# Input projections of three of four mixers moved from a stage of their own into the interleaved mixer schedule

## The chip, the cores and the metric

The program runs on the 8 cores of one Trainium2 chip. Every core does the same work on its own share of the batch: one prompt sequence and 16 short sample sequences. The cores exchange nothing. The metric is the device time of the slowest core in microseconds (us).

## The reference, cut to what matters

Two layers. Each projects the activations `h` (1024 features per token) by one matrix `w_in` of 3864 columns, and splits the result among four mixers A, B, C and D:

```python
proj = h @ w_in
(a_q, a_k, a_v, a_beta, a_alpha, a_gate, b_q, b_f, b_i, b_gate,
 c_q, c_k, c_v, c_lr, c_gate, d_q, d_k, d_v, d_gate) = jnp.split(proj, ...)
conv_out = silu(causal conv of width 4 over a_q, a_k, a_v)
s_a, o_a = _segmented(_delta_chunk, ...)     # A: gated delta rule, q and k l2-normed
b_k = (1.0 - lbh) * jax.nn.sigmoid(-z)       # B: gated recurrence, z = b_f
s_b, o_b = _segmented(_gla_chunk, s_hgrn, (silu(b_q), b_k, b_i, log1p(-b_k)))
s_c, o_c = _segmented(_gla_chunk, s_gla,  (c_q, c_k, c_v, log_sigmoid(c_lr @ gla_wg + b) / 16))
s_d, o_d = _segmented(_gla_chunk, s_ret,  (rope(d_q), rope(d_k), d_v, fixed decay))
o = concat(norm(o_m) * silu(gate_m) for m in A, B, C, D) @ w_out
x = _layer_norm(ALPHA * x + o, ...)
x = _layer_norm(ALPHA * x + (silu(x @ w_gate) * (x @ w_up)) @ w_down, ...)
```

`_gla_chunk` and `_delta_chunk` are recurrences over blocks of 64 tokens. A's has a triangular solve in every block. Mixer A doesn't read what is projected for B, C and D; each mixer reads only its own columns.

## The kernel before

**Tiles and passes.** Tokens go in tiles of 256 (features on the partitions, tokens along the free dimension). There are 8 full tiles and a ninth of 128 tokens, half of them sample tokens with states of their own. Each tile goes through both layers; one tile in one layer is called a pass here, so there are 16 full passes and two half ones. All of a pass stands in the program in one order, and every engine takes its instructions in that order; the class `Tracker` adds the semaphore waits (a tile or PSUM bank is written when its readers are done, and read when its writer is).

**A pass** has these parts: the input projection; the mixers; the output projection (`sb_oT,sb_slab`); layer norm 1; the feed-forward network; layer norm 2. Weights were cast to bf16 once, at the start, into the DRAM tensor `wslab`, by DMAs on POOL's queue in the order in which they are used; each pass reads them again in slabs of 256 columns into four SBUF buffers (`sb_slab`), on SP's queue.

**The input projection** goes over the 16 entries of `SLABS`. A slab holds two channels of 128 columns (aq0, aq1, ak0, ..., dg1), 32 channels in all (one of 8 columns, one of 16). A channel is 8 matmuls of 256 columns (`ps<-sb_xTb,sb_slab`) into one PSUM bank, out of a ring of six (`st6`), and then what its kind asks for: a copy (`aq`, `ak`, `av`, `cq`, `ck`), Silu on ACT (`bq` and the gates `ag`, `bg`, `cg`, `dg`), Exp on ACT, three operations on DVE with a RECIPROCAL among them, and Ln on ACT (`bf`), two masked copies into `sb_bdt` by ACT and DVE, four small matmuls with the constant `I2` and a copy into `vpair` (`bi`, `cv`, `dv`: `ps<-sb_c,sb_bdt` and `sb_vpB`, `sb_vpC`, `sb_vpD`), or a matmul with `rot` and three DVE operations (`dq`, `dk`). Silu is in another table of ACT than Exp and Ln.

**The mixers** are two Python generators, `gen_A` and `gen_G`, which a loop takes in turn:

```python
_gens = [gen_A(), gen_G()]
while _gens:
    for g_ in list(_gens):
        try:
            next(g_)
        except StopIteration:
            _gens.remove(g_)
```

What one does up to a `yield` is a step. The order of the program is A's step 1, G's step 1, A's step 2, and so on; when one has ended, the other goes on alone. In a full pass `gen_A` has 72 steps:

- steps 1 to 6: the convolution of cb[0] to cb[5] (four DVE operations, then Silu on ACT)
- steps 7 to 10: l2 norms (square on DVE, a matmul `ps<-sb_fm,sb_c`, then one operation on DVE, Ln and Exp on ACT, one on DVE); step 11: decay and beta from `sb_ba`, a serial chain on four partitions
- steps 12 to 29: head pair 0. 12 makes `vpair` (`ps<-sb_c,sb_bdt`); 13 to 16 are the chunk steps, each with some ten small matmuls from `sb_rowx`, `sb_ebl`, `sb_kTbd`; 17 and 18 make the decay masks on ACT and DVE; 19 to 28 solve the triangular system (`ps<-sb_bdt`), 29 makes `kpair`. Steps 30 to 47: the same for pair 1
- steps 48 to 71: the recurrence, eight blocks of three steps, of which each waits for the one before (`sb_kTbd`, `sb_TT`, `sb_att`, `sb_bdq`, `sb_kp`); 72 does nothing

`gen_G` has 18 steps each for B, C and D (8 of preparation: scan, Exp, masks, matmuls `sb_bdqG,sb_bdt`; 10 of states: `sb_vp*,sb_kpG` and `sb_vp*,sb_attG`), an empty one, and 8 of `head_norm` for all three (`sb_nstatG`, then six slots, each two DVE operations, four matmuls `ps<-sb_c,sb_bdt`, one DVE operation): 63 steps. Its PSUM banks are the ring `G` (banks 5 and 6). After both, `head_norm` does A's two slots alone, and the output projection follows.

## Time and profile before

| | |
|---|---|
| median of the runs shown | 8509.68 us (2 runs, 8492.88 to 8526.48) |
| the profiled execution | 8543.16 us; span of its slowest core, core 3: 8542.1 us |
| spans of the other cores | 8482.5 to 8525.9 us |
| one full pass, layer 1 of tile 4: start of its projection to start of its output projection | 4344.68 to 4656.47 us |
| TensorE (PE) busy over the span | 5525.8 us, 65% |
| mean granted TensorE clock, core 3 | 0.670 |

The passes repeat: the output projections of layer 0 start 924 to 945 us apart from tile 1 to tile 7. One full pass therefore stands for fourteen. Tile 0 is different because its weights are still being cast, and tile 8 because it is half as wide and carries the sample states. The engines' busy times alone don't say what ends the time: no engine is busy for more than 65%.

### The profile page before, as it was taken

To read this page: it belongs to the slowest core of one execution; us is meant where nothing else is said; L and a number is where in the kernel's file an instruction comes from. 1 tells how busy PE (TensorE), PEld (TensorE's weight loads), DVE (VectorE), ACT (ScalarE), POOL (GpSimd) and SP (SyncE) were. 2 spreads that over 40 slices of the span, in tenths; PEclk is the share of its full clock that TensorE was granted. 3 is DMA by queue.
4 is the path that set the end of the run, shared out by engine and by line. 5 is a ranking of instruction groups with operands and counts; after the bars stand their busy time and mean duration, and the time that the engine had idled before them with its cause. 6 is when DMAs were issued, how large, how long until landed. Compare 5 with 4: busy or idle time off the path is not lost.

```text
span 8542.1 us, 109013 instructions; the slowest of 8 cores (8482.5 to 8542.1 us)
## 1 busy us (share of the span) xinstructions
PE 5525.8 (65%) x31440; PEld 4566.2 (53%) x31440; DVE 2978.7 (35%) x7529; ACT 1861.6 (22%) x4248; POOL 104.6 (1%) x120
## 2 busy tenths in 40 slices
PE   4757667675767676765767676767767576765554
PEld 3636556564646465654656565645656464653433
DVE  2414333333433243433333242433333343324243
ACT  2112121212131221212121222222121312121111
POOL 1110000000000000000000000000000000000000
PEclk7676766667675767665666657676766667665656
DMA  9991211212030303021130303031212103031413
GB/s 136 107 170 29 86 54 61 69 48 92 10 119 1 118 23 104 26 82 59 36 94 10 127 4 122 8 102 39 91 39 78 63 11 119 11 118 29 135 26 107
DMA packets 351701, 589.31 MB, mean 69 GB/s; under 512 B 128546, under 2 KB 212918, under 8 KB 351116
## 3 DMA queue, kind: packets, MB, share of 16 engines
q1 hardware_dynamic: 218188, 527.70, 19.7%
q0 software_dynamic: 132928, 54.63, 7.6%
q8 instruction: 266, 4.36, 0.2%
q14 instruction: 319, 2.61, 0.1%
HBM read 620.12 MB, written 71.39 MB: 81 GB/s over the span
## 4 chain that ended last, share of the span: by engine, by line
PE 56%; DVE 17%; DMA 9%; ACT 9%; issue 8%; DVEq 1%; ACTq 0%; SPq 0%
PE ps L135 55%; DMA sb_slab<-wslab 6%; DVE sb_fm L155 4%; DVE sb_bdt L164 2%; ACT sb_fm L152 2%; PE ps L139 1%; ACT L152 1%; ACT sb_bdt L152 1%; DVE sb_fm L171 1%; DMA sb_o_allG<-xp 1%; ACT sb_xT L152 1%; ACT sb_x1T L152 1%; DVE sb_bdt L155 1%; DVEq L61 1%; DVE sb_fm L186 1%
## 5 line engine op out<-in xcount | busy, mean ns | idle before, releaser
L135 PE MATMUL ps<-sb_x1Tb,sb_slab 128*128 128x256 bf16 (+1 forms) x6336 | 786.2, 290 | 405.5 <-ACT sb_x1Tb L152 292.1
L135 PE MATMUL ps<-sb_c,sb_bdt 128*128 128x64 f32 x2176 | 487.0, 397 | 730.8 <-DVE sb_bdt L164 551.2
L135 PEld LDWEIGHTS ps<-sb_x1Tb,sb_slab 128*128 128x128 bf16 x6336 | 631.0, 106 | 562.5 <-issue 456.4
L135 PEld LDWEIGHTS ps<-sb_c,sb_bdt 128*128 128x128 f32 x2176 | 443.9, 302 | 813.0 <-issue 813.0
L135 PE MATMUL ps<-sb_xTb,sb_slab 128*128 128x256 bf16 (+3 forms) x4608 | 708.3, 326 | 247.9 <-ACT sb_xTb L152 202.0
L135 PEld LDWEIGHTS ps<-sb_xTb,sb_slab 128*128 128x128 bf16 (+1 forms) x4608 | 529.6, 122 | 406.0 <-issue 281.9
L135 PE MATMUL ps<-sb_bdt 128*128 128x128 f32 x3808 | 566.6, 309 | 62.6 <-ACT sb_bdt L175 53.5
L135 PEld LDWEIGHTS ps<-sb_bdt 128*128 128x128 f32 x3808 | 526.5, 220 | 99.1 <-issue 95.0
L135 PE MATMUL ps<-sb_fm,sb_c 128*128 128x256 f32 (+1 forms) x1008 | 313.8, 451 | 362.7 <-DVE sb_fm L155 218.4
L175 ACT COPY sb_bdt<-ps 128x512 f32<-128x512 f32 (+1 forms) x405 | 218.5, 540 | 1247.5 <-PE ps L135 1221.2
L135 PEld LDWEIGHTS ps<-sb_fm,sb_c 128*128 128x128 f32 x1008 | 204.4, 226 | 435.0 <-issue 416.0
L135 PE MATMUL ps<-sb_fm,sb_slab 128*128 128x256 bf16 (+1 forms) x3168 | 382.5, 284 | 78.1 <-DMA sb_slab<-wslab 72.5
L152 ACT ACTIVATE sb_fm<-ps 128x256 f32<-128x256 f32 (+1 forms) x666 | 241.9, 373 | 871.5 <-PE ps L135 863.4
L155 DVE TENSOR_TENSOR sb_fm<-ps,sb_fm 128x256 bf16<-128x256 f32 (+1 forms) x396 | 162.4, 410 | 771.3 <-PE ps L135 765.5
L135 PEld LDWEIGHTS ps<-sb_fm,sb_slab 128*128 128x128 bf16 x3168 | 310.0, 104 | 147.8 <-issue 99.9
L152 ACT ACT_TABLE_LOAD x217 | 278.4, 1283 | 275.6 <-PE ps L135 132.2
L135 PE MATMUL ps<-sb_c,sb_rowx 4*128 4x1 f32 (+1 forms) x1088 | 271.0, 358 | 88.9 <-DVE sb_rowx L155 88.9
L135 PEld LDWEIGHTS ps<-sb_c,sb_rowx 4*128 4x128 f32 x1088 | 255.6, 320 | 105.3 <-issue 99.7
L152 ACT ACTIVATE sb_fm<-sb_fm 128x256 f32<-128x256 f32 (+1 forms) x576 | 214.3, 402 | 420.6 <-DVE sb_fm L164 120.1
L175 ACT COPY sb_sm<-ps 128x64 f32<-128x64 f32 x272 | 57.8, 213 | 957.4 <-PE ps L135 926.3
L155 DVE TENSOR_TENSOR sb_bdt<-ps,sb_bdt 128x512 f32<-128x512 f32 (+2 forms) x225 | 137.3, 610 | 346.1 <-PE ps L135 344.8
L135 PE MATMUL ps<-sb_bdqG,sb_bdt 128*128 128x128 f32 x816 | 145.1, 333 | 112.8 <-DVE sb_bdt L171 112.8
(234 smaller groups left out, 8139.7 us busy)
## 6 DMA issues: line engine op xcount, KB each, us to landing
sb_slab<-wslab SPq DMA_DIRECT2D x720, 512.0 KB, 4.4
sb_slab<-wslab SPq DMA_DIRECT2D x288, 352.0 KB, 3.8
wslab<-w_in POOLq DMA_DIRECT2D x28, 512.0 KB, 64.1
wslab<-w_g POOLq DMA_DIRECT2D x22, 512.0 KB, 98.6
wslab<-w_u POOLq DMA_DIRECT2D x22, 512.0 KB, 101.8
wslab<-w_d POOLq DMA_DIRECT2D x32, 352.0 KB, 53.3
sb_o_allG<-xp SPq DMA_DIRECT2D x15, 512.0 KB, 4.0
y_p<-sb_o_allG SPq DMA_DIRECT2D x15, 512.0 KB, 2.6
```

The lines of the kernel that those rows point to most:

```text
L61: self.eng[e].wait_ge(sem, val)
L135: return self.op("pe", lambda e: e.matmul(out, lhsT, rhs, start=start, stop=stop), [lhsT, rhs], [out])
L139: return self.op("pe", lambda e: e.transpose(out, in_, ident), [in_, ident], [out])
L152: return self.op("act", lambda e: e.activation(out, in_, func, **kw), rd, [out])
L155: return self.op(eng, lambda e: e.tensor_tensor(out, in0, in1, op), [in0, in1], [out])
L164: return self.op(eng, lambda e: e.tensor_scalar(out, in0, s1, None, op0), rd, [out])
L171: return self.op("dve", lambda e: e.scalar_tensor_tensor(out, in0, scalar, in1, op0, op1), rd, [out])
L175: return self.op(eng, lambda e: e.copy(out, in_), [in_], [out])
L186: return self.op("dve", lambda e: e.reciprocal(out, in_), [in_], [out])
```

## The change

The projection's loop body becomes a generator `stageA(slab_list, inter)` with a `yield` after every channel. Before the mixers only `SLABS[0:4]` is run to its end: aq0 to av1, aba and ag0, 8 channels. The other 24 go into `gen_G`, ahead of the preparation of the mixer that needs them: SLABS 4 to 8 (ag1, bq0, bq1, bf0, bf1, bi0, bi1, bg0, bg1, cq: 10 steps) before B, 9 to 11 (ck, cv0, cv1, clr, cg0, cg1: 6 steps) before C, 12 to 15 (dq0, dq1, dk0, dk1, dv0, dv1, dg0, dg1: 8 steps) before D. There they use the bank ring `G` instead of `st6` and `prep`, and the temporaries `tmpG` (six) and `next_bdtG` (two). `gen_G` has 87 steps now; `gen_A` is as it was. No arithmetic is changed.

```diff
-                for (c0, c1, chs) in SLABS:
-                    w = c1 - c0
-                    sv = load_slab("in", l, c0, 8, w)
-                    for (name, cc, cw) in chs:
-                        b = bank("st6")
...
+                def stageA(slab_list, inter):
+                    bk = (lambda: bank("G")) if inter else (lambda: bank("st6"))
+                    bkp = (lambda: bank("G")) if inter else (lambda: bank("prep"))
+                    tm = tmpG if inter else tmp
+                    vbf = next_bdtG if inter else next_bdt
+                    for (c0, c1, chs) in slab_list:
+                        w = c1 - c0
+                        sv = load_slab("in", l, c0, 8, w)
+                        for (name, cc, cw) in chs:
+                            b = bk()
...
+                            elif kind in ("bi", "cv", "dv"):
...
+                                vb = vbf()
...
+                                pb = bkp()
+                                for c in range(nch):
+                                    T.matmul(pb[:, c * 64:(c + 1) * 64], vb[:, c, :], I2)
...
+                            yield
+
+                for _ in stageA(SLABS[0:4], False):
+                    pass
...
                 def gen_G():
                     for m in ("B", "C", "D"):
                         mi = MIX.index(m)
+                        for _ in stageA(SLABS[{"B": 4, "C": 9, "D": 12}[m]:{"B": 9, "C": 12, "D": 16}[m]], True):
+                            yield
                         for pr in range(2):
```

What this moves is seen at three places of a full pass.

ACT's queue, convolution and l2 norms, before. With buffer numbers: sb_fm9, sb_fm10 and sb_fm11 are results of A's convolution (Silu), sb_fm34 to sb_fm36 and sb_eblc1 belong to B's preparation (Exp), `sb_fm39<-sb_fm39 x2` is Ln and Exp of an l2 norm.

```order
L152 ACTIVATE sb_fm9<-sb_fm40 128x256
L175 COPY sb_kpG0<-ps6 128x512
L152 ACTIVATE sb_fm10<-sb_fm39 128x256
L152 ACTIVATE sb_fm34<-sb_fm33 128x256
L152 ACTIVATE sb_fm35<-sb_fm33 128x256
L152 ACTIVATE sb_fm36<-sb_fm36 128x256
L152 ACTIVATE sb_eblc1<-sb_fm33 128x4
L152 ACTIVATE sb_fm11<-sb_fm40 128x256
L152 ACTIVATE sb_fm39<-sb_fm39 128x256 x2
L175 COPY sb_kpG1<-ps6 128x512
L152 ACTIVATE sb_fm40<-sb_fm40 128x256 x2
L152 ACTIVATE sb_fm39<-sb_fm39 128x256 x2
```

The same place after: sb_fm34<-ps5 and sb_fm25 are Exp and Ln of bf1, sb_fm14 and sb_fm15 are the gates bg0 and bg1 (Silu).

```order
L152 ACTIVATE sb_fm10<-sb_fm39 128x256
L152 ACTIVATE sb_fm34<-ps5 128x256
L152 ACTIVATE sb_fm25<-sb_fm34 128x256
L152 ACTIVATE sb_fm11<-sb_fm40 128x256
L152 ACTIVATE sb_bdt9<-ps6,sb_c128 128x4x64
L175 COPY sb_vpB0<-ps5 128x256
L152 ACTIVATE sb_bdt10<-ps6,sb_c128 128x4x64
L175 COPY sb_vpB1<-ps5 128x256
L152 ACTIVATE sb_fm39<-sb_fm39 128x256 x2
L152 ACTIVATE sb_fm14<-ps6 128x256
L152 ACTIVATE sb_fm40<-sb_fm40 128x256 x2
L152 ACTIVATE sb_fm15<-ps5 128x256
```

B's preparation has left this place and B's channels have come: a Silu of a gate now stands between the Ln and Exp of one l2 norm and those of the next.

PE's queue, chunk steps of head pair 1, before. The rows of `sb_vpC,sb_attG` are C's state steps.

```order
L135 MATMUL ps<-sb_vpC,sb_attG 128x64
L135 MATMUL ps<-sb_Sch,sb_bdqG 128x64
L135 MATMUL ps<-sb_vpC,sb_attG 128x64
L135 MATMUL ps<-sb_Sch,sb_bdqG 128x64
L135 MATMUL ps<-sb_c,sb_rowx 128x1 x3
L135 MATMUL ps<-sb_ebl,sb_c 128x1
L135 MATMUL ps<-sb_rowx,sb_c 128x128
L135 MATMUL ps<-sb_c,sb_rowx 128x128
L135 MATMUL ps<-sb_kTbd 128x128
L135 MATMUL ps<-sb_bdq,sb_kTbd 128x128
L135 MATMUL ps<-sb_rowx,sb_c 128x128
L135 MATMUL ps<-sb_vpC,sb_kpG 128x64 x8
```

The same place after.

```order
L135 MATMUL ps<-sb_rowx,sb_c 128x128
L135 MATMUL ps<-sb_xTb,sb_slab 128x256 x8
L135 MATMUL ps<-sb_c,sb_bdt 128x64 x4
L135 MATMUL ps<-sb_c,sb_rowx 128x1 x3
L135 MATMUL ps<-sb_ebl,sb_c 128x1
L135 MATMUL ps<-sb_rowx,sb_c 128x128
L135 MATMUL ps<-sb_c,sb_rowx 128x128
L135 MATMUL ps<-sb_kTbd 128x128
L135 MATMUL ps<-sb_bdq,sb_kTbd 128x128
L135 MATMUL ps<-sb_rowx,sb_c 128x128
L135 MATMUL ps<-sb_xTb,sb_slab 16x256 x8
L135 MATMUL ps<-sb_lrT,sb_wgc 128x256
```

Between the chunk steps of pair 1 stand the channels of C, cv1 and clr here, where before stood C's states.

PE's queue, the end of a pass, before: the last steps of A's recurrence, then A's norm and the output projection (`sb_oT`).

```order
L135 MATMUL ps<-sb_Sp1A,sb_kTbd 128x64
L135 MATMUL ps<-sb_sm,sb_TT 128x64
L135 MATMUL ps<-sb_sm,sb_att 128x64
L135 MATMUL ps<-sb_Sp1A,sb_bdq 128x64
L135 MATMUL ps<-sb_sm,sb_kp 128x64
L135 MATMUL ps<-sb_Sp1A,sb_kTbd 128x64
L135 MATMUL ps<-sb_sm,sb_TT 128x64
L135 MATMUL ps<-sb_sm,sb_att 128x64
L135 MATMUL ps<-sb_Sp1A,sb_bdq 128x64
L135 MATMUL ps<-sb_sm,sb_kp 128x64
L135 MATMUL ps<-sb_c,sb_bdt 128x64 x8
L135 MATMUL ps<-sb_oT,sb_slab 128x256 x64
```

The end of a pass after. The last row of A's recurrence (`sb_sm,sb_kp`) stands eight rows above the first of these.

```order
L135 MATMUL ps<-sb_Sch,sb_bdqG 128x64
L135 MATMUL ps<-sb_vpD,sb_kpG 128x64 x4
L135 MATMUL ps<-sb_vpD,sb_attG 128x64
L135 MATMUL ps<-sb_Sp1D,sb_bdqG 128x64
L135 MATMUL ps<-sb_vpD,sb_attG 128x64
L135 MATMUL ps<-sb_Sch,sb_bdqG 128x64
L135 MATMUL ps<-sb_vpD,sb_attG 128x64
L135 MATMUL ps<-sb_Sch,sb_bdqG 128x64
L135 MATMUL ps<-sb_vpD,sb_attG 128x64
L135 MATMUL ps<-sb_Sch,sb_bdqG 128x64
L135 MATMUL ps<-sb_c,sb_bdt 128x64 x32
L135 MATMUL ps<-sb_oT,sb_slab 128x256 x64
```

Before, all of `gen_G` had ended almost three blocks before the end of the recurrence (its six norm slots stand among the blocks); now D's state steps from the output of head pair 0 on and all six slots of the norm follow behind the recurrence, alone. The row of 32 is eight slots of four matmuls, G's six and A's two.

## Rows read from the trace of the kernel before

**Rows 1.** The page's first part: span and busy time of each engine.

```profile
span 8542.1 us, 109013 instructions; the slowest of 8 cores (8482.5 to 8542.1 us)
PE 5525.8 (65%) x31440; PEld 4566.2 (53%) x31440; DVE 2978.7 (35%) x7529; ACT 1861.6 (22%) x4248; POOL 104.6 (1%) x120
```

**Rows 2.** Busy time by stretch of one pass: stretch, its length, engines, PEclk, DMA.

```profile
4355.00:4417.00 62.00, 43.29 (x255) 32.56 (x253) 18.61 (x39) 18.83 (x37) 0.00 (x0) 0.70 0.34 107
4417.00:4464.00 47.00, 12.88 (x44) 9.37 (x43) 26.49 (x69) 19.60 (x40) 0.00 (x0) 0.50 0.04 12
4464.00:4518.00 54.00, 50.90 (x281) 46.84 (x281) 19.69 (x43) 11.71 (x26) 0.00 (x0) 0.66 0.00 1
4518.00:4576.00 58.00, 53.16 (x279) 49.48 (x280) 23.95 (x56) 11.01 (x25) 0.00 (x0) 0.63 0.00 1
4576.00:4646.00 70.00, 41.20 (x172) 37.24 (x169) 24.83 (x73) 4.50 (x20) 0.00 (x0) 0.51 0.00 1
```

**Rows 3.** PE's timeline: projection at both clock levels, and what ended waits before it.

```profile
4371.26 1.92 PE L135 MATMUL ps<-sb_xTb,sb_slab 128*128 128x256 bf16 x8
4397.98 1.23 PE L135 MATMUL ps<-sb_xTb,sb_slab 128*128 128x256 bf16 x8
4399.81 0.78 PE L135 MATMUL ps<-sb_fm,sb_c 128*128 128x256 f32 x2 [0.61 <-ACT sb_fm L175]
4411.73 1.89 PE L135 MATMUL ps<-sb_c,sb_bdt 128*128 128x64 f32 x8 [1.31 <-DVE sb_bdt L164]
```

**Rows 4.** ACT's table loads: all of them, and two in the timeline of the l2 norms.

```profile
L152 ACT ACT_TABLE_LOAD x217 | 278.4, 1283 | 275.6 <-PE ps L135 132.2 <-DVE sb_bdt L164 74.0 <-DVE sb_fm L164 33.1
4436.96 1.28 ACT L152 ACT_TABLE_LOAD   x1 [1.82 <-DVE sb_fm L164]
4438.26 0.93 ACT L152 ACTIVATE sb_fm<-sb_fm 128x256 f32<-128x256 f32 x2
```

**Rows 5.** DVE's timeline: a channel bf, and one convolution (its last three operations).

```profile
4365.76 1.75 DVE L186 RECIPROCAL sb_fm<-sb_fm 128x256 f32<-128x256 f32 x1
4411.96 1.67 DVE L171 SCALAR_TENSOR_TENSOR sb_fm<-sb_fm,sb_pp 128x256 f32<-128x256 f32 x3
```

**Rows 6.** PE's timeline: step 11 of A, head pairs, end of the pass.

```profile
4453.15 1.01 PE L135 MATMUL ps<-sb_ba,sb_c 8*4 8x256 f32 x2
4463.92 1.94 PE L135 MATMUL ps<-sb_c,sb_bdt 128*128 128x64 f32 x8 [9.76 <-ACT sb_bdt L152]
4517.98 1.08 PE L135 MATMUL ps<-sb_c,sb_bdt 128*128 128x64 f32 x8 [0.51 <-DVE sb_TT L155]
4552.84 8.66 PE L135 MATMUL ps<-sb_bdt 128*128 128x128 f32 x48 [0.82 <-ACT sb_bdt L175]
4576.23 0.38 PE L135 MATMUL ps<-sb_Sp1A,sb_kTbd 128*128 128x64 f32 x2
4583.77 1.91 PE L135 MATMUL ps<-sb_vpD,sb_kpG 128*128 128x64 f32 x8
4635.86 0.63 PE L135 MATMUL ps<-sb_Sp1A,sb_kTbd 128*128 128x64 f32 x2
4640.66 0.63 PE L135 MATMUL ps<-sb_Sp1A,sb_kTbd 128*128 128x64 f32 x2
4650.40 1.94 PE L135 MATMUL ps<-sb_c,sb_bdt 128*128 128x64 f32 x8 [4.73 <-DVE sb_bdt L164]
4653.79 1.94 PE L135 MATMUL ps<-sb_c,sb_bdt 128*128 128x64 f32 x8 [1.46 <-DVE sb_bdt L164]
4656.47 10.28 PE L135 MATMUL ps<-sb_oT,sb_slab 128*128 128x256 bf16 x64 [0.74 <-DVE sb_oT L171]
```

**Rows 7.** DVE's timeline: the norm of gen_G, its first operation and its first slot.

```profile
4597.82 0.68 DVE L790 TENSOR_REDUCE sb_nstatG<-sb_o_allG 128x8 f32<-128x512 f32 x1
4607.86 0.81 DVE L164 TENSOR_SCALAR sb_bdt<-sb_o_allG,sb_c 128x256 f32<-128x256 f32 x2
```

**Rows 8.** The chain that ended last, in tile 0: waits for weight slabs.

```profile
452.50 11.50 DMA sb_slab<-wslab
```

More of the change, by code:

```diff
@@ L717, in build_program @@
-                if dbg == "proj" and l == 0 and ti in (0, 8):
-                    o_ = 0 if ti == 0 else 2048
-                    T.dma(dbg_d[:, o_ + 0:o_ + nt], qk[("B", "q")][0][:, 0:nt])
-                    T.dma(dbg_d[:, o_ + 256:o_ + 256 + nt], qk[("B", "k")][1][:, 0:nt])
-                    T.dma(dbg_d[:, o_ + 512:o_ + 512 + nt], qk[("B", "g")][1][:, 0:nt])
-                    T.dma(dbg_d[:, o_ + 768:o_ + 768 + nt], qk[("C", "g")][0][:, 0:nt])
-                    T.dma(dbg_d[:, o_ + 1024:o_ + 1024 + nt], qk[("D", "q")][1][:, 0:nt])
-                    T.dma(dbg_d[:, o_ + 1280:o_ + 1280 + nt], qk[("D", "k")][0][:, 0:nt])
-                    T.dma(dbg_d[:, o_ + 1536:o_ + 1536 + 256], vpair[("B", 1)][:].rearrange("p c v -> p (c v)"))
-                    T.dma(dbg_d[:, o_ + 1792:o_ + 1792 + nt], xT[:, 3, 0:nt])
```

133 lines of the change are left out of this document (64 added, 69 removed).

## Prediction

> **What bounds the kernel now.** I began with the page: no engine is busy for more than 65% of the 8542.1 us [rows 1]. So the time is set by waits, stretch by stretch, and the passes repeat. I took one, layer 1 of tile 4, and read its busy time by stretch [rows 2]; the reader should look at PE's share in each. The channels that the change moves fill 4355 to 4417: PE is busy for 43.3 of 62 us. Then convolution and l2 norms, 4417 to 4464: 12.9 of 47, at a clock of 0.50. Pairs 0 and 1 are bound by PE: 50.9 of 54 and 53.2 of 58 us. The recurrence, 4576 to 4646: 41.2 of 70. Last, the timelines of PE and DVE show why PE waits where it does [rows 3 to 7]: one operation on another engine that the next matmul needs. The change offers 62 us of work to the 34 us of idle PE in the first stretch of the mixers and the 29 us in the recurrence. Whether it fills them depends on the order in every queue, so I walked the new order of a pass, with the durations of these rows.
>
> **1. Start to pair 0.** Before, PE reaches pair 0 at 4463.9 [rows 6], 109.3 us after aba and ag0 end (4354.6; the stretch boundary at 4355 is taken there). After, A's steps begin at 4354.6.
> - Convolution, 6 steps of about 2.1 us of DVE (0.35 and then 1.67 us for the last three operations [rows 5]), 12.6 us. Between them stand two bf, each Exp, then 2.7 us on DVE with a RECIPROCAL of 1.75 [rows 5], which holds the next convolution: 5.4 us. ACT changes its table four times, of 1.28 us [rows 4], of which three hold DVE or are held by it, and bi0 waits for the last: with the Exps and waits some 8.5 us. Sum: 26.5 us.
> - bi0 and bi1: each matmuls, two masked copies, then the four matmuls with `I2` at 1.9 us [rows 3]; step 7's square and matmul between them. To the end of bi1: 8.5 us.
> - Three l2 norms. ACT loads the table before Ln (1.28, then 0.93 for Ln and Exp [rows 4]), DVE 0.8, the norm's matmul 1.2; the gate's eight matmuls at 1.7 to 1.9 [rows 3], load and Silu 1.7. cq needs no load. 8 us for each of the two that follow a gate, since the queues let none of it overlap: the next Ln stands behind the Silu in ACT's queue, and the gate's matmuls behind the norm's in PE's. The first is 3.5 us, as it follows bi1. 19.5 us.
> - The rest of the last norm with cq's matmuls, 2.6, and step 11: from its matmul to pair 0 there are 10.8 us now (4453.15 to 4463.92 [rows 6]). 13.4 us. Then B's first preparation step stands ahead of step 12's copies: 3.3 us.
>
> That is 71 us, **38 us less**. B's ten channels are nearly hidden, but B's preparation and three of its state steps are pushed on.
>
> A count supports this part. The order of ACT's functions, with Silu in one table and Exp and Ln in another, gives 217 changes before, just what the trace has [rows 4], and 289 after: four more in each pass, 5.1 us of ACT by 1283 ns.
>
> On this the Trainium skill goes further: the page "ScalarE: Activation LUTs", What ACT_TABLE_LOAD costs, puts a drain of about 1380 ns on top of the 1283 of each switch. The trace doesn't show it: the Exp starts 1.30 us after the load does [rows 4]. By that rule the four more would be 10.7 us of a pass and the sum below would be some 80 us higher.
>
> **2. Pair 0**, 54.1 us (4463.9 to 4518.0 [rows 6]). B's states and C's preparation leave, B's preparation and all its states come, and ck. By PE that is +2; the masks wait for three more DVE operations, but the chunk steps have less beside them. 53.5 us, **0**.
>
> **3. Pair 1**, 58.2 us (4518.0 to 4576.2), bound by PE. To the solve it takes 34.9 (4517.98 to 4552.84 [rows 6]), of which 12 are C's states (by the starts of PE's rows there; its slow 64-column matmuls of 8 rows are 1.9 us, as D's at 4583.77 [rows 6]). Now C's channels stand there: cv0 and cv1 at 1.7 + 1.3 of wait + 1.9, clr at 3.7, cg0 and cg1 at 1.7: 17. They don't cover the masks: colsb's copy stands behind cg1's Silu, and the Exp needs a table load, so PE idles some 7 us where C's states were. 48. The solve then takes 26 instead of 23.4, with C's preparation and first states. 74 us, **16 more**.
>
> **4. Recurrence**, 69.4 us now (4576.2 to 4645.6), with D's states and the norm inside. One block alone is 4.8 us (4635.86 to 4640.66 [rows 6]), and its three steps leave PE 2.6 idle. After: five steps with C's states, 14; eight with D's channels, 27 (each rope channel 1.7 + 0.6 of wait [rows 3] + 1.0, dv as cv above, and A's own matmuls; 32 at the low clock, 21 at the high, so the middle); eight with D's preparation, 23, where A's small operations queue behind its scans, masks and Exps; four with D's first states, 6. 70 us, **0 or 1 more**.
>
> **5. Behind the recurrence.** Now there is only A's norm: 4645.6 to 4656.5, 10.9 us. After, D's remaining states (twice 3.4 of PE, once 1.9, and a scan) come first: 9.3 (the 1.9 is the row at 4583.77 [rows 6]). Then the norm, 10.0 us from its first reduction to its first slot (4597.82 to 4607.86 [rows 7]) plus two masked copies 0.8; six slots at 3.4 (4650.40 to 4653.79 [rows 6]), 20.4; then A's as now, 10.8. In the trace all six slots stand among recurrence steps that wait anyway. 51 us, **40 more**.
>
> Sum: −38 + 0 + 16 + 1 + 40 = **+18 to +19**; I take 17.5, since the clock may be high for part of C's channels. SP's queue keeps its order in full passes; four slab buffers are loaded as before. In tile 0 feed-forward waits for weights being cast, 11.5 us a slab [rows 8], and hides the loss: 0. In tile 8, I add 20 us a pass: the same tail, in part at half width, and slab loads of C and D that now stand behind B's and C's state stores in SP's queue. This queue isn't in the rows; from 0 (all prefetched) to 40, and I take the middle. Total 14 × 17.5 + 2 × 20 = **285 us**. The profiled execution would go from 8543 to 8828; against the median of the runs, which is 33 us lower, **8795 us, +3.4%**.
>
> **Rivals.**
> - *It fills the gaps (faster).* The two idle stretches hold 63 us, the moved work 43 of PE. If ACT and DVE keep up, part 1 gains 50 instead of 38 (12 more), pair 1 costs 6 instead of 16 (10 more), and D's channels hide in the recurrence's waits (8 more). From +17.5 that leaves −12.5 a pass: 8509.7 − 14 × 12.5 = 8335 us. For it: PE idles 63 us. Against it: the order in ACT's queue in part 1, and the 32 matmuls in a row at the end, which follow from the counts of steps alone (87 against 72). 0.13. The Trainium skill argues this way (page "Perfetto Trace Analysis", Optimization Strategy: regimes with different busiest engines may gain from being interleaved); the rows agree that the regimes differ, by 43.3 of 62 against 12.9 of 47, but don't show that PE's work can be reached past the waits.
> - *The clock pays the loss (no change).* The granted clock is 0.50 in the stretch of l2 norms, 0.51 in the recurrence, 0.70 in the projection [rows 2], and eight matmuls take 1.92 us at the low and 1.23 at the high level [rows 3]. If bf16 channels among the chunk and recurrence steps lift it to the high level, chunk steps and states, some 60 us of PE in parts 3 and 4, shrink by up to a quarter: −13 a pass. +4 × 14 + 30: 8595 us. For it: in the solve, where matmuls are dense, it does rise. Against it: in the chunk steps PE is busy for over nine tenths and the clock of the stretch is still only 0.66. 0.24. The page "TensorE: Matmul & The Clock Gate", What's actually happening, has activity releasing the throttle, which favours this case; the chunk steps show that being busy isn't enough.
> - *Two banks and late slabs (slower still).* The moved channels share two PSUM banks with gen_G's states instead of six; if a channel's matmuls wait for the copy of the one before the last in the recurrence too, 24 channels × 0.4 us, and if A's steps lose more to D's preparation (+3), a pass is +30: 8509.7 + 420 + 60 = 8990. 0.10.
> - *The gaps close and B's channels cost nothing, but C's and D's behave as I say* ends near +6 a pass, 8600, and is counted with no change.
>
> **How the numbers follow.** My forecast, +9 to +26 a pass, has 0.53. A measurement of this kernel tells about 2% from no change. Slower by over 2% (above 8680): 0.53 and 0.10, 0.63. Within 2%: 0.24. Faster: 0.13. The range takes the forecast's own bounds and the clock case, and a little of the rest: 8500 to 8930.
>
> **What would show it.** In the profile after: 289 table loads; between A's last recurrence matmul and the output projection some 50 us with eight slots at 3.4; 68 to 74 us from ag0 to pair 0 and 70 to 78 for pair 1. I am wrong if the tail is under 35 us, if the clock in the recurrence is above 0.7, or if PE's waits for ACT in the l2 norms are short because the chain runs in less than 6 us.

## The result and the profile after

The changed kernel is slower: 8751.1 us median (8713.6 to 8805.6, 11 runs) against 8495.2 us (8474.2 to 8607.0, 10 runs) of the kernel before, run beside it. The ratio is 1.029, 95% interval 1.026 to 1.032. The forecast was 8795 us and slower by over 2%.

Page of the profiled execution after, span and engines, then one group of matmuls and the table loads. These answer to [rows 1] and [rows 4].

```profile
span 8749.0 us, 109392 instructions; the slowest of 8 cores (8680.7 to 8749.0 us)
PE 5414.8 (62%) x31440; PEld 4428.1 (51%) x31440; DVE 2992.7 (34%) x7529; ACT 1947.4 (22%) x4320; POOL 104.6 (1%) x120
...
L135 PE MATMUL ps<-sb_c,sb_bdt 128*128 128x64 f32 x2176 | 473.6, 388 | 1024.3 <-DVE sb_bdt L164 558.8
...
L152 ACT ACT_TABLE_LOAD x289 | 370.8, 1283 | 555.8 <-PE ps L135 377.7
```

PE is busy for 111 us less in a span that is 207 us longer, so the loss is waiting. There are 289 table loads, as counted in advance. The matmuls `ps<-sb_c,sb_bdt` have 1024 us of idle time ahead of them, where they had 731 before: the norm's slots are among these.

Busy time by stretch of the same pass as in [rows 2] (layer 1 of tile 4, now 4402 to 4723). The stretches are the projection ahead of the mixers, A's steps up to head pair 0, pair 0, pair 1, the recurrence and what follows it. Columns: stretch and length, PE, PEld, DVE, ACT, POOL, PEclk, DMA share, GB/s.

```profile
4402.00:4412.00 10.00, 9.91 (x67) 7.59 (x68) 0.91 (x3) 2.30 (x7) 0.00 (x0) 0.75 0.41 123
4412.00:4481.00 69.00, 22.43 (x106) 14.86 (x104) 29.28 (x69) 28.88 (x53) 0.00 (x0) 0.59 0.14 48
4481.00:4536.00 55.00, 50.20 (x283) 45.71 (x283) 20.17 (x45) 11.57 (x25) 0.00 (x0) 0.68 0.00 1
4536.00:4607.00 71.00, 54.64 (x309) 46.41 (x307) 22.20 (x46) 15.12 (x30) 0.00 (x0) 0.66 0.07 23
4607.00:4672.00 65.00, 43.48 (x239) 37.58 (x239) 25.46 (x78) 13.47 (x40) 0.00 (x0) 0.69 0.10 33
4672.00:4723.00 51.00, 24.82 (x107) 23.07 (x107) 21.37 (x50) 1.61 (x6) 0.00 (x0) 0.50 0.00 0
```

What the reader should see: the first 10 us are the eight channels that stay, which stood ahead of [rows 2] before (4344.7 to 4355). The 62 and 47 us that followed them have become 69. But a last stretch of 51 us is there, in which PE is busy for 24.8 us and ACT for 1.6.

PE's timeline of that pass: the four matmuls of the l2 norms, the start of pair 0, C's last wait in pair 1, and the end of the pass from the last matmul of A's recurrence. These answer to [rows 6].

```profile
4438.19 1.94 PE L135 MATMUL ps<-sb_c,sb_bdt 128*128 128x64 f32 x8 [14.21 <-DVE sb_hist L176]
4439.93 1.17 PE L135 MATMUL ps<-sb_fm,sb_c 128*128 128x256 f32 x2
...
4449.87 1.19 PE L135 MATMUL ps<-sb_fm,sb_c 128*128 128x256 f32 x2 [3.71 <-DVE sb_fm L155]
...
4457.78 1.19 PE L135 MATMUL ps<-sb_fm,sb_c 128*128 128x256 f32 x2 [5.01 <-DVE sb_fm L155]
...
4465.68 1.19 PE L135 MATMUL ps<-sb_fm,sb_c 128*128 128x256 f32 x2 [5.00 <-DVE sb_fm L155]
...
4480.90 1.94 PE L135 MATMUL ps<-sb_c,sb_bdt 128*128 128x64 f32 x8 [11.80 <-ACT sb_bdt L152]
...
4581.80 1.09 PE L139 MATMUL ps<-sb_c,sb_bdt 128*128 128x128 f32 x4 [7.97 <-DVE sb_bdt L171]
...
4671.61 0.63 PE L135 MATMUL ps<-sb_sm,sb_kp 128*128 128x64 f32 x2
4672.03 0.63 PE L135 MATMUL ps<-sb_vpD,sb_attG 128*128 128x64 f32 x2
...
4692.92 1.94 PE L135 MATMUL ps<-sb_c,sb_bdt 128*128 128x64 f32 x8 [11.26 <-DVE sb_bdt L164]
4696.60 1.94 PE L135 MATMUL ps<-sb_c,sb_bdt 128*128 128x64 f32 x8 [1.74 <-DVE sb_bdt L164]
...
4716.86 1.94 PE L135 MATMUL ps<-sb_c,sb_bdt 128*128 128x64 f32 x8 [4.72 <-DVE sb_bdt L164]
4720.26 1.94 PE L135 MATMUL ps<-sb_c,sb_bdt 128*128 128x64 f32 x8 [1.46 <-DVE sb_bdt L164]
```

The convolutions leave PE waiting for 14.21 us in one piece. The norms stand 9.9, 7.91 and 7.90 us apart; before they were 5.1 to 6.3 us apart, with steps of B but nothing of the projection between them. Behind the recurrence the eight slots of the norm follow each other with nothing but PE's wait for DVE between them.

**The anatomy of a pass.** For every kernel I read five places of PE's timeline in each full pass of tiles 1 to 7 and averaged them (13 or 14 passes). In some executions the cores of one die have a lower granted clock and take longer, so each row is one core of the die that was the shorter, and the ratios here leave such slow runs out, while the medians count every run. "Start" runs from the first projection matmul to the first chunk step of pair 0; "pair 0" and "pair 1" end where their systems are solved; the recurrence ends with its last `sb_sm,sb_kp`; the tail ends at the output projection. The last columns are the steps of `gen_G` in a full pass (`gen_A` has 72; for even_t8, the rounds of the loop that its 87 steps take) and the time from the output projection of tile 7 to that of tile 8 (layer 1).

```
kernel           core  start  pair0  pair1  recurr.  tail  |  sum   steps  tile 8
before             5   118.7   51.4   57.4    69.2   10.8  | 307.5    63    976.1
after              1    80.5   49.6   70.5    67.7   50.7  | 319.0    87   1053.0
b_only             7   114.1   48.1   58.6    70.7   21.0  | 312.6    73    990.4
c_only             2    99.8   65.7   61.7    76.1   10.9  | 314.2    69   1029.8
d_only             3    99.2   51.0   70.5    73.9   14.2  | 308.8    71    998.9
tile8_old          3    80.1   48.0   70.3    68.4   50.7  | 317.5    87    986.3
ring3              6    80.4   49.4   69.8    68.0   50.7  | 318.3    87   1049.0
order_b            7    69.1   49.0   70.2    68.9   50.7  | 307.9    87   1018.4
paired             6    71.5   62.0   67.2    73.3   27.9  | 301.9    75   1008.1
b_order            5   103.5   48.3   59.3    70.6   21.0  | 302.6    73    973.6
paired_order_t8    0    70.2   61.7   66.7    73.2   27.9  | 299.7    75    969.3
bd_paired_t8       2    83.3   53.3   74.5    76.0   17.6  | 304.7    72    977.1
mixed_t8           2    63.2   62.7   59.8    73.7   37.0  | 296.4    77    969.9
even_t8            6    69.0   65.1   66.4    85.5   17.7  | 303.6    72    973.8
```

How exact is this? after and tile8_old have the same instructions in these passes, and ring3 differs from them in banks alone: 319.0, 317.5 and 318.3. Cores of one die in one execution differ by more: 316.4 to 319.5 in after, 301.9 to 304.6 in paired. Sums that differ by less than 3 us are not apart. The tail is steadier, 50.7 and 27.9 on every one of these cores, and tile 8 less: 967 to 982 us on the die of the first row.

**The account**, for the cores of the first two rows, by the starts of their output projections. Core 5 of before has a span of 8492.1 us, core 1 of after 8717.1: +225.0 (the slowest cores: 8542.1 and 8749.0, +206.9). To layer 1 of tile 0, 923.90 and 931.21: +7.3. The 14 passes to layer 1 of tile 7, at 7401.61 and 7549.41: +140.5, 10.0 a pass. Tile 8: +76.9. Behind it: +0.3.

### The profile page after: what moved, and what is told of

Read it like the earlier page. It is cut to its first block, busy times and chain, and to the rows that moved or that the text cites. A ratio compares the mean times of both kernels' runs of the same rounds, so it can differ in the third digit from the quotient of the medians.

```text
span 8749.0 us, 109392 instructions; the slowest of 8 cores (8680.7 to 8749.0 us)
## 1 busy us (share of the span) xinstructions
PE 5414.8 (62%) x31440; PEld 4428.1 (51%) x31440; DVE 2992.7 (34%) x7529; ACT 1947.4 (22%) x4320; POOL 104.6 (1%) x120
## 4 chain that ended last, share of the span: by engine, by line
PE 54%; DVE 18%; ACT 10%; issue 9%; DMA 8%; DVEq 1%; ACTq 0%; SPq 0%
PE ps L135 52%; DMA sb_slab<-wslab 6%; DVE sb_fm L155 4%; ACT L152 2%; ACT sb_fm L152 2%; DVE sb_bdt L164 2%; DVE sb_fm L171 2%; PE ps L139 1%; ACT sb_bdt L152 1%; DVE sb_bdt L155 1%; ACT sb_xT L152 1%; DMA sb_o_allG<-xp 1%; ACT sb_x1T L152 1%; DVE sb_oT L171 1%; DVEq L61 1%
## 5 line engine op out<-in xcount | busy, mean ns | idle before, releaser
L135 PE MATMUL ps<-sb_xTb,sb_slab 128*128 128x256 bf16 (+3 forms) x4608 | 794.4, 342 | 359.0 <-ACT sb_xTb L152 202.7
L135 PEld LDWEIGHTS ps<-sb_fm,sb_slab 128*128 128x128 bf16 x3168 | 312.6, 105 | 128.6 <-issue 80.7
L139 PE MATMUL ps<-sb_c,sb_bdt 128*128 128x128 f32 x544 | 128.5, 379 | 167.4 <-DVE sb_bdt L171 167.4
L135 PE MATMUL ps<-sb_rowx,sb_c 4*128 4x128 f32 x544 | 207.2, 481 | 0.0
```

The costliest lines, as they stand in the source:

```text
L135: return self.op("pe", lambda e: e.matmul(out, lhsT, rhs, start=start, stop=stop), [lhsT, rhs], [out])
L139: return self.op("pe", lambda e: e.transpose(out, in_, ident), [in_, ident], [out])
```

## The experiments

The first four kernels split the change by mixer and by tile, with the same edit and another expression for `moved`. It is shown for b_only:

```diff
+                moved = "B"
+                CUT = {"B": (4, 9), "C": (9, 12), "D": (12, 16)}
                 for _ in stageA(SLABS[0:4], False):
                     pass
+                for m_ in "BCD":
+                    if m_ not in moved:
+                        for _ in stageA(SLABS[CUT[m_][0]:CUT[m_][1]], False):
+                            pass
...
-                        for _ in stageA(SLABS[{"B": 4, "C": 9, "D": 12}[m]:{"B": 9, "C": 12, "D": 16}[m]], True):
-                            yield
+                        if m in moved:
+                            for _ in stageA(SLABS[CUT[m][0]:CUT[m][1]], True):
+                                yield
```

**b_only: only B's ten channels are moved.**

> Only B's ten channels are moved into gen_G; C's and D's stay in the projection before the mixers, so gen_G has 73 steps against 72 of gen_A. Theory (what costs is the length of gen_G, whose norm then runs alone, and C's channels in place of C's states in pair 1): the gain ahead of pair 0 stays (38 to 40 us a pass), the tail after the recurrence falls from 51 to some 16 us, the recurrence grows to about 84, so a pass is some 20 us shorter than before: ratio to the kernel before 0.965, between 0.955 and 0.98. Rival (interleaving loses because Silu, Exp and Ln alternate in ACT's queue and two PSUM banks are shared): B's are the channels that alternate tables, so this run keeps most of the loss: ratio 1.01 to 1.03.

Measured: 8593.9 us, ratio 1.011 (1.004 to 1.017), 312.6 us a pass. The theory as I put it there fell, and the ratio is the one the rival gave. I had booked the whole 38 us gained ahead of pair 0 to B. In the table, the start gains 4.6 us by B's channels, 18.9 by C's and 19.5 by D's (the next two runs), together 43.0 against 38.2 when all move. C's and D's channels gain there simply by being gone. B's ten channels stay ahead of pair 0; they run beside the convolutions and l2 norms, and nearly all their time comes back as longer steps. The tail is 10.2 us longer with 73 steps of `gen_G` beside A's 72, and makes the loss; I had expected some 5. The recurrence takes 70.7 us where I had put 84.

**c_only: only C's six channels.**

> Only C's six channels are moved; gen_G has 69 steps. They then stand beside the solve of pair 0, where PE is busy and fast. Theory: about no change, +1 us a pass from D's preparation pushed towards the recurrence: ratio 0.995 to 1.007. Rival (any moved channel hides in PE's idle time): -13 us a pass, ratio 0.98.

Measured: 8656.6 us, ratio 1.019 (1.012 to 1.026), 314.2 us a pass. Of the 18.9 us gained at the start, 14.3 come back in pair 0, 4.3 in pair 1 and 6.9 in the recurrence: the channels stand in pair 0 here, where PE had been busy for 50.9 of 54 us [rows 2]. A pass costs 6.7 us more, tile 8 takes 54 us more, and neither was expected: the result lies above both expectations.

**d_only: only D's eight channels.**

> Only D's eight channels are moved; gen_G has 71 steps. They stand beside the solve of pair 1, and D's preparation and states go into the recurrence with the norm. Theory: 0 to +3 us a pass, ratio 1.00 to 1.01. Rival (a moved channel hides): -20 us a pass, ratio 0.97.

Measured: 8613.3 us median (8494.6 to 8631.5), too scattered for a ratio. By the trace a pass takes 308.8 us, against 307.5: −19.5 at the start, +13.1 in pair 1, +4.7 in the recurrence, +3.4 in the tail. This agrees with the theory, but 1.3 us is less than two cores of one execution can differ by.

**tile8_old: the whole change, but tile 8 in the old order** (`moved = "" if has_s else "BCD"`).

> The changed kernel, but tile 8 in the old order. Theory (in tile 8 C's and D's slab loads stand in SP's queue behind state stores): tile 8 takes 978 us again instead of 1051, 72 us less, and PE's waits for slabs in it are 38 instead of 80 us; ratio to the kernel before 1.020. Rival (tile 8 loses by its own tail as the full tiles do, 9 us a pass, and the rest is noise of one profile): 20 us less, ratio 1.027.

Measured: 8666.7 us, ratio 1.020 (1.013 to 1.026); tile 8 takes 986.3 us where the changed kernel takes 1053.0, and the kernel before 976.1 (969 to 986, 1044 to 1053 and 967 to 982 over the four cores of the table's dies). So the loss is in tile 8's own order; the run takes back all of that order, and doesn't tell SP's queue from the rest. Two rows of the waits of PE in tile 8, on the slowest cores, show what the queue does, the first of the changed kernel (7581 to 8631), the second of this one (7628 to 8601): what was waited for, us in total, times, longest.

```profile
PE ps L135 <- DMA sb_slab<-wslab: 62.5, 25, 9.9
```

```profile
PE ps L135 <- DMA sb_slab<-wslab: 31.6, 37, 3.8
```

The timeline of SP's queue, changed kernel, layer 1 of tile 8:

```profile
8365.48 0.38 SPq L118 DMA_DIRECT2D hgrn_s<-sb_Ss  x1
8369.37 0.37 SPq L118 DMA_DIRECT2D sb_Ss<-shgrn  x1
8388.90 0.38 SPq L118 DMA_DIRECT2D hgrn_s<-sb_Ss  x1
8389.37 4.01 SPq L118 DMA_DIRECT2D hgrn_p<-sb_Sp1B  x2
8394.28 2.75 SPq L118 DMA_DIRECT2D sb_slab<-wslab  x3
```

and PE's timeline at C's first channel:

```profile
8385.92 2.05 PE L135 MATMUL ps<-sb_vexp,sb_kpG 128*128 128x512 f32 x2 [1.61 <-DVE sb_vexp L155]
8397.75 1.01 PE L135 MATMUL ps<-sb_xTb,sb_slab 128*128 128x128 bf16 x8 [9.79 <-DMA sb_slab<-wslab]
```

The load of C's slab is issued at 8394.28, behind B's four state stores, of which the second waits for DVE's last result until 8388.90. SP's queue shows no wait ahead of that load but those for B's result and for B's own stores, and PE then waits 9.79 us for the data. This comes at each of the three mixers in each layer (5.14, 9.79 and 8.12 us of waits in layer 1; 5.24, 9.85 and 7.01 in layer 0). They sum to 45 us. Since tile8_old waits more for other slabs, all waits for slabs together fall by 31 us (I had 42), of the 78 that tile 8 is shorter by on these two cores. Against the kernel before the queue costs less: on the cores of the table PE waits 39.8 us for slabs in tile 8 there, 62.8 in the changed kernel.

The rest is the tail. Measured as in the table, a pass of tile 8 (mean of its two, in the kernel before and in the changed one) takes 100.4 and 75.8 us for the start, with C's and D's waits for slabs still to come; 175.8 and 170.4 from there to A's last `sb_sm,sb_kp`, with those waits inside; and 72.5 and 141.7 from there to the output projection. The last stretch of layer 1, kernel before and changed kernel, cores of the table:

```profile
8304.57 0.63 PE L135 MATMUL ps<-sb_sm,sb_kp 128*128 128x64 f32 x2
8370.71 1.09 PE L135 MATMUL ps<-sb_c,sb_bdt 128*128 128x64 f32 x4 [4.06 <-DVE sb_bdt L164]
```

```profile
8460.66 0.63 PE L135 MATMUL ps<-sb_sm,sb_kp 128*128 128x64 f32 x2
8501.82 1.03 PE L135 MATMUL ps<-sb_xTb,sb_slab 128*128 128x128 bf16 x8
8524.11 1.19 PE L135 MATMUL ps<-sb_bdqG,sb_bdt 128*128 128x128 f32 x4 [2.32 <-DVE sb_bdt L171]
8582.32 1.09 PE L135 MATMUL ps<-sb_c,sb_bdt 128*128 128x64 f32 x4 [8.33 <-DVE sb_bdt L164]
```

D's last channels (8501.82), its preparation (8524.11), its states and the whole norm (from 8582.32) stand behind A's recurrence, which has fewer blocks in this tile. This tail is 69 us a pass longer, 138 in tile 8; the start gives back 49 and the middle 11.

The next four take the costs one by one.

**ring3: three PSUM banks for B's and C's moved channels.**

```diff
+        rr = {"G3": [0, (5, 6, 7)], "big": [0, (0, 1, 2)], ...
...
+                    g_ = "G3" if slab_list[0][0] < 2840 else "G"
+                    bk = (lambda: bank(g_)) if inter else (lambda: bank("st6"))
+                    bkp = (lambda: bank(g_)) if inter else (lambda: bank("prep"))
```

> The whole change, but the moved channels of B and C take three PSUM banks in turn (5, 6 and 7) instead of two. Theory (waits for banks aren't what the change costs): within 1 us a pass of the changed kernel, ratio 1.025 to 1.033. Rival (two banks hold the channels): 5 to 10 us a pass less, ratio 1.013 to 1.02.

Measured: 8748.7 us, ratio 1.027 (1.020 to 1.033), 318.3 us a pass. No segment differs from the changed kernel's by more than 0.7 us. Two banks for these channels aren't what the change costs; D's channels kept their two and were not tried with three.

**order_b: B's ten channels sorted by ACT's tables.**

```diff
+                    chans = [(n_, cc_, cw_, c0_, c1_) for (c0_, c1_, chs_) in slab_list for (n_, cc_, cw_) in chs_]
+                    if inter and chans[0][0] == "ag1":
+                        o_ = ["ag1", "bq0", "bg0", "bg1", "bq1", "cq", "bi1", "bf0", "bf1", "bi0"]
+                        chans = sorted(chans, key=lambda x_: o_.index(x_[0]))
```

> The whole change, with the ten channels of B in another order: those with a Silu (ag1, bq0, bg0, bg1, bq1) and cq beside A's convolution steps, whose functions are Silu too, then bi1, bf0, bf1, bi0 beside the l2 norms (Exp and Ln). By count ACT changes its table 145 times instead of 289. Theory (alternating tables hold the in-order queues ahead of pair 0): the stretch from the start of A's steps to pair 0 shortens by 9 to 12 us a pass, ratio to the kernel before 1.012 to 1.018. Rival (the table loads lie beside other waits; the stretch is set by the sum of DVE's and PE's own work in order): 2 us a pass or less, ratio 1.026 to 1.030.

Measured: 8521.8 us, ratio 1.002 (0.999 to 1.005), 307.9 us a pass. The start is 11.4 us shorter and the other segments are as they were, within 1.2: the term was right, in size too. The ratio is lower than I gave because tile 8 is 35 us shorter as well, and the stretch up to layer 1 of tile 0 by 21, which I hadn't counted. ACT's timeline of the six convolutions shows why. First the changed kernel; Silu of a convolution is `sb_fm<-sb_fm` of 0.42 us, but the one at 4424.84 is the Ln of bf0:

```profile
4419.86 0.42 ACT L152 ACTIVATE sb_fm<-sb_fm 128x256 f32<-128x256 f32 x1 [1.44 <-DVE sb_fm L171]
4420.30 1.28 ACT L152 ACT_TABLE_LOAD   x1
4421.59 0.38 ACT L152 ACTIVATE sb_fm<-ps 128x256 f32<-128x256 f32 x1
4424.84 0.42 ACT L152 ACTIVATE sb_fm<-sb_fm 128x256 f32<-128x256 f32 x1 [2.87 <-DVE sb_hist L176]
4426.92 1.28 ACT L152 ACT_TABLE_LOAD   x1 [1.66 <-DVE sb_fm L171]
4428.22 0.42 ACT L152 ACTIVATE sb_fm<-sb_fm 128x256 f32<-128x256 f32 x1
4428.65 1.28 ACT L152 ACT_TABLE_LOAD   x1
```

and order_b at the same steps:

```profile
4342.15 0.42 ACT L152 ACTIVATE sb_fm<-sb_fm 128x256 f32<-128x256 f32 x1 [1.41 <-DVE sb_hist L176]
4342.47 0.36 ACT L152 ACTIVATE sb_fm<-ps 128x256 f32<-128x256 f32 x1
4344.25 0.42 ACT L152 ACTIVATE sb_fm<-sb_fm 128x256 f32<-128x256 f32 x1 [1.41 <-DVE sb_hist L176]
4344.57 0.37 ACT L152 ACTIVATE sb_fm<-ps 128x256 f32<-128x256 f32 x1
```

In order_b a convolution and a Silu channel take 2.10 us together, the time of DVE's operations alone. In the changed kernel one with a bf beside it takes 8.4 us (4419.86 to 4428.22): load, Exp, 2.87 us of waiting for DVE, Ln, DVE's convolution, load. From the first convolution's Silu to the sixth's it is 23.0 us there (4413.53 to 4436.57) and 10.5 us here. The Trainium skill says the same on the page "ScalarE: Activation LUTs", Rules for kernel authors: group functions by their table and do all of one before switching. The trace agrees, and shows where the gain arises: beside the convolutions four loads went, 5.1 us, and 12.5 were gained, since what stands between the loads waits in two queues; a part is given back in the norms, which stand up to 8.5 us apart there with the bf between them.

**paired: two moved channels a step.**

```diff
-                            yield
+                            if name == chs[-1][0]:
+                                yield
```

> The whole change, but the generator of the moved channels yields after every slab (two channels) instead of after every channel, so that gen_G has 75 steps against A's 72 instead of 87. Theory (the tail of 40 us a pass is only a matter of step counts): the stretch behind the recurrence falls from 51 to about 21 us; what stood there goes into the recurrence, which takes about 11 us more, and B's channels weigh more on the convolution steps but leave the l2 norms earlier. Net 10 to 17 us a pass less than the changed kernel, ratio to the kernel before 1.000 to 1.012. Rival (the work in the tail costs the same wherever it stands, since the recurrence is already full of it): the recurrence grows by as much as the tail shrinks, ratio 1.025 to 1.03.

Measured: 8445.0 us, ratio 0.990 (0.987 to 0.994), 301.9 us a pass. This is one line away from the changed kernel, and 3.8 points below it; the ratio is lower than either expectation. Tile 8, which I hadn't counted, is 45 us shorter. Against the changed kernel: start −9.0, pair 0 +12.4, pair 1 −3.3, recurrence +5.6, tail −22.8. The tail behaved as the theory says (28 us where I expected 21), and 14.7 of its 22.8 us are paid again in the head pairs and the recurrence, so the shorter tail is worth 8 us a pass and the shorter start 9. The start was not foreseen. PE's timeline of paired shows the norms there:

```profile
4335.82 0.79 PE L135 MATMUL ps<-sb_fm,sb_c 128*128 128x256 f32 x2 [0.68 <-DVE sb_fm L155]
4341.49 1.19 PE L135 MATMUL ps<-sb_fm,sb_c 128*128 128x256 f32 x2 [4.88 <-DVE sb_fm L155]
4345.32 1.19 PE L135 MATMUL ps<-sb_fm,sb_c 128*128 128x256 f32 x2 [2.64 <-DVE sb_fm L155]
4351.58 1.19 PE L135 MATMUL ps<-sb_fm,sb_c 128*128 128x256 f32 x2 [2.51 <-DVE sb_fm L179]
```

B's channels are through with the convolutions, and no gate stands between the norms: 5.7, 3.8 and 6.3 us apart instead of 9.9, 7.9 and 7.9. The table loads are back to 217.

**b_order: only B's channels, sorted, nothing in tile 8.**

> Only B's channels are moved (C's and D's stay in the projection), in the order of the run that sorts them by ACT's table, and nothing is moved in tile 8. gen_G has 73 steps, ACT changes its table 121 times where the kernel before does 217 times. Theory: against moving B's channels alone in the old order (313.7 us a pass) 9 to 12 us less, about 303 us a pass where the kernel before has 309.8: ratio 0.980 to 0.99. Rival (the order of the tables doesn't matter): 313 us a pass, ratio 1.005 to 1.012.

Measured: 8396.4 us, ratio 0.985 (0.980 to 0.991), 302.6 us a pass. That is 10.0 us less than b_only, and the start is 10.6 shorter: the theory again, and a kernel that beats the one before by 1.5%.

The last four try whether the remedies add up.

**paired_order_t8: both, and tile 8 in the old order** (the list of channels as in order_b, with the `yield` behind every second one).

> The whole change with both remedies, two moved channels a step and B's channels in the order of ACT's tables, and with tile 8 projected in the old order. The two remedies meet: with two channels a step the two bf stand beside a convolution and an l2 norm again, and by count ACT changes its table 217 times, as before. Theory (what pairing gives in the tail and what sorting gives ahead of pair 0 are separate terms): a pass of 290 to 298 us and tile 8 as before, ratio 0.965 to 0.980. Rival (both gains come from one place, the start of the pass): 301 us a pass, ratio 0.984 to 0.99 by tile 8 alone.

Measured: 8353.1 us (8341.0 to 8356.3), ratio 0.980 (0.975 to 0.986), the fastest kernel of the study. The ratio is at the edge of the theory's range. But a pass takes 299.7 us, 2.2 less than paired's (299.1 to 300.2 against 301.9 to 304.6 over the cores of a die), the start only 1.4 less, and tile 8 gives 39 us. For the pass the rival was right: pairing puts the two bf beside convolutions again, and the loads are 217 as in paired. The two remedies work on the same microseconds at the start.

**mixed_t8: B in seven steps, the two bf last.**

```diff
+                        o_ = ["ag1", "bq0", "bg0", "bg1", "bq1", "cq", "bi1", "bi0", "bf0", "bf1"]
...
+                            if (ic_ in (1, 3, 4, 5, 6, 7, 9)) if chans[0][0] == "ag1" else (ic_ % 2 == 1):
+                                yield
```

> As paired_order_t8, but B's ten channels go in seven steps, the two bf last and beside the first l2 norm: ag1 with bq0, bg0 with bg1, bq1, cq, bi1, bi0, bf0 with bf1. By count ACT changes its table 153 times. gen_G has 77 steps. Theory (each table change beside the convolutions or norms costs about what it lasts, 4 to 5 a pass): 5 to 8 us a pass less ahead of pair 0 than paired_order_t8 and 2 to 4 more behind the recurrence, ratio 0.960 to 0.975. Rival (two more steps cost as much as the tables give): the same as paired_order_t8.

Measured: 8379.7 us median (8348.3 to 8456.5), too scattered for a ratio. On the core of the table a pass takes 296.4 us, 3.3 less than in paired_order_t8: the start is 7.0 us shorter, as expected, the tail 9.1 longer for two steps more where I gave 2 to 4, and pair 1, of which I had said nothing, 6.9 shorter. The four cores of that die end at 8261 to 8270 us, where paired_order_t8 has 8331 to 8350 on all eight; by the medians of the slowest cores it isn't faster. Which of the two is the better stays open.

**bd_paired_t8: C's channels stay in the projection** (`moved = "" if has_s else "BD"`).

> As paired_order_t8, but C's six channels stay in the projection ahead of the mixers. Theory (C's channels cost in the head pairs, which PE bounds, what they cost in the projection): within 3 us a pass of paired_order_t8, ratio within 0.01 of its. Rival (they fill waits of PE there): 8 us a pass or more slower than paired_order_t8.

Measured: 8538.8 us, ratio 0.999 (0.994 to 1.003), 304.7 us a pass, 5.0 more than paired_order_t8. That lies between the theory (3) and the rival (8); the ratio, 1.8 points off, speaks for the rival. C's channels gain something when they move with the others, though alone they lost (c_only). By the table, without them D's channels come earlier and lengthen pair 1 (74.5 against 66.7), and 13.1 us are back at the start; pair 0 is 8.4 us shorter, the tail 10.3. So what a channel costs depends on what else stands in its place; I have no rule for it.

**even_t8: 87 steps spread over 72.** `gen_G` takes a second step in every fourth round from the twelfth.

```diff
+                    twice_ = moved and round_ >= 12 and round_ % 4 == 0 and len(_gens) == 2
+                    for g_ in list(_gens) + (_gens[1:] if twice_ else []):
```

> The whole change with B's channels sorted by ACT's tables, one channel a step, and tile 8 in the old order; the loop over the two generators takes two steps of gen_G in every fourth round from the twelfth on, so that its 87 steps end with A's 72. ACT changes its table 153 times by count. Theory (the tail is work that finds waits of PE if it is spread over the head pairs and the recurrence): against the sorted kernel (309.1 us a pass, 50.7 of it behind the recurrence) the tail falls to some 14 us, the head pairs and the recurrence grow by 20 to 26, a pass is 292 to 299 us, ratio to the kernel before 0.965 to 0.980. Rival (the head pairs are bound by PE and the recurrence is full, so what leaves the tail is paid in whole there): 305 to 309 us a pass, ratio 0.990 to 1.000.

Measured: 8510.2 us, ratio 0.996 (0.991 to 1.001), 303.6 us a pass. Against order_b the start is the same and the tail falls by 33.0 us, and pair 0, pair 1 and the recurrence take 28.9 more (+16.1, −3.8, +16.6). The theory's 292 to 299 is missed; of the two the rival is nearer, and its ratio holds. What leaves the tail is paid again where A's steps are, by seven eighths. PE was busy for 41 of 70 us in the recurrence before [rows 2]; its idle time wasn't free for the taking.

## Why the prediction was right, and where not

The sign and the size were right: +3.0% measured by the medians beside each other, +3.4% forecast. The sign is earned by the walk through the queues, term by term. That the size is so near is in part luck, as the last lines show. Step by step:

1. **Start to pair 0: −38 forecast, −38.2 measured.** Its parts, in the pass shown: convolutions 26.5 forecast, some 25 measured (4411.9 to the end of the sixth Silu at 4437.0); norms 8 apart, 7.91 and 7.90; A's steps to pair 0 71 forecast, 69.0 measured. order_b shows the reason given, tables and a RECIPROCAL in queues that go in order, to be the cause of 11 of these 69 us. The sentence that B's ten channels are nearly hidden was wrong, though the sum wasn't: b_only gains only 4.6 us there, and I read that sentence into the expectation of b_only.
2. **Pair 0: 0 forecast, −1.8 measured.** Right.
3. **Pair 1: +16 forecast, +13.1 measured.** The idle wait behind C's channels was there (7 forecast, 7.97 at 4581.80); no run takes it away, so its reason stays a reading of the queues. The solve behind it takes 23.9 us in the pass shown (4583.7 to 4607.6), 23.4 before, where I had 26. (The four items of my sum up to the solve make 47 us, not the 48 that I wrote.)
4. **Recurrence: +1 forecast, −1.5 measured.** Its parts were not as given. PE's timeline at D's channels, changed kernel:

```profile
4619.25 1.91 PE L135 MATMUL ps<-sb_xTb,sb_slab 128*128 128x256 bf16 x8
4623.07 1.91 PE L135 MATMUL ps<-sb_xTb,sb_slab 128*128 128x256 bf16 x8
4626.54 1.04 PE L135 MATMUL ps<-sb_xTb,sb_slab 128*128 128x256 bf16 x8
...
4641.96 1.04 PE L135 MATMUL ps<-sb_xTb,sb_slab 128*128 128x256 bf16 x8
```

   From the third channel on the clock is at its high level, 1.04 us instead of 1.91 with a granted clock of 1.00 (4627 to 4642), and all eight take 23.7 us where I had 27. The granted clock of the stretch is 0.69; before it was 0.51 [rows 2]. Over the 14 passes it is 0.69 on this core and 0.72 on the core of the table, and 0.53 before. I had called that a sign that I am wrong: "if the clock in the recurrence is above 0.7". The clock case, which I gave 0.24, did come in the recurrence. It paid some 3 us more there than the middle that I had taken (8 against the low level), not the 13 a pass that it needed, since in pair 0 and pair 1 the clock stayed at 0.68 and 0.66 (0.69 and 0.68 over the passes, 0.65 and 0.68 before). The sign was badly chosen: it was met, and the kernel is slower all the same. I had also misread the high level: the 1.23 us of [rows 3] is from a stretch with a granted clock of 0.81 on the slowest core; at 1.00 the eight matmuls take 1.04 in the kernel before too (core 5, 4374.27).
5. **Tail: +40 forecast, +39.9 measured.** The table shows that it follows from counts of steps: 63 or 69 steps of `gen_G` leave 11 us behind A's recurrence, 71 or 72 leave 14 to 18 (even_t8 with its 72 rounds too), 73 leave 21, 75 leave 28, 77 leave 37 and 87 leave 50.7, in every kernel. I argued that the slots stood in waits and so the tail is a loss in whole. even_t8 corrects this: put beside A's steps again, the same work costs 29 of its 33 us. The counts decide where the time is spent, and less how much: paired pays 15 of its 23 us again, even_t8 29 of 33. That the slots were nearly free before, because gen_G's own work ended early enough to leave room beside the recurrence, fits these numbers, but no run shows it by itself.
6. **The sum.** The five terms as I gave them make 19 a pass, and 11.5 were measured for the mixers (10.0 by whole passes) against 17.5 taken. No step failed; pair 1 and the recurrence, by 2.9 and 2.5 us, are the terms mis-sized, pair 0 by 1.8, and all three went one way.
7. **Tile 8: mis-sized.** +40 forecast in all, +76.9 measured. I gave 20 us a pass, the middle of 0 and 40, for "the same tail, in part at half width" and for slab loads behind the state stores in SP's queue. The queue does what I said, but PE's waits for slabs grow by only 23 us in both passes together. The tail is the term that was too small: +69 a pass here, where it is +40 in a full pass, with 25 gained at the start and 5 in the middle. By single mixers the tile takes 14, 54 and 23 us more for B, C and D.

Between the forecast (+285) and this trace (+225) lie −105 in the passes (14 × (10.0 − 17.5)), +37 in tile 8 and +8 in tile 0 and the end. So the passes' loss was forecast at 245 us and is 140, and a tile 8 that is nearly twice as bad covers a third of the difference. With tile 8 as forecast the loss would have been 188 us, 2.2%.

## What to carry to other kernels

Before interleaving two streams of steps, count the steps of both: what the longer one has left at the end is laid bare, and the step size (one `yield` for two channels here, 3.8 points of the time) matters as much as the idea. But most of what leaves the end is paid again where it goes. Count them for the short tile too: with fewer steps in one stream there, more of the other is left over. Order the work that is interleaved by what it shares with its neighbours: sorting ten channels by ACT's table took 11 us off each pass, at the cost of nothing. Look at the queues that a moved step issues into: a weight load moved behind a store waits for the store's data, up to 9.9 us at a time here.

## What the runs showed of the hardware

- The granted clock of TensorE rose in the recurrence (0.51 to 0.69 in the pass shown; 0.53 to 0.72 over 14 passes, on the cores of the table) when bf16 channels of eight matmuls stood among its small float32 matmuls, and eight such matmuls took 1.91 us at 4623.07 and 1.04 at 4626.54. In the head pairs, where PE is busy for a greater share, it was 0.66 to 0.68 in that pass. That it is the bf16 channels that raise it was not tried by itself.
- In the projection of one pass of the kernel before, the clock was granted 0.81 on core 3, where eight matmuls took 1.23 us [rows 3], and 1.00 on core 5, where they took 1.04.
- ACT's table load takes 1.28 us, and the function behind it starts 1.29 or 1.30 us after the load does (4420.30 and 4421.59; 4426.92 and 4428.22), in every run. What an alternation costs beyond that comes from the order: 8.4 us for one bf between two convolutions, with two loads in it.
